# SwiGLU up projections with both halves of x as one 512-column operand

**Profiler page.** How to read it: one execution, slowest core, us unless ns; L and a number is a source line. 1 busy time by engine, 2 the same in 40 slices (tenths; PEclk the granted TensorE clock), 3 DMA queues, 4 the chain that set the end, 5 groups by cost and what they waited for, 6 DMA issues and landing times.

```text
span 1152.8 us, 20369 instructions
## 1 busy us (share of the span) xinstructions
PE 1087.1 (94%) x8602; PEld 989.5 (86%) x8602; DVE 686.1 (60%) x789; ACT 542.1 (47%) x577; POOL 165.9 (14%) x148
## 2 busy tenths in 40 slices
PE   5999899999979999998999998999999899999986
PEld 5978787989879999878999986889887799998875
DVE  6757555767667778445445434478876645454354
ACT  5484133534456666336554333535743554444352
POOL 1000371000002211001212301050000112221000
PEclk8999999999989999998999999899999999999989
DMA  8534123526455555544655555545433556555540
GB/s 264 184 114 158 60 76 111 180 91 215 146 164 184 182 182 183 185 155 148 186 184 186 188 189 180 186 133 169 158 110 110 176 172 187 183 187 188 193 146 36
DMA packets 125295, 185.29 MB, mean 161 GB/s; under 512 B 3184, under 2 KB 96672, under 8 KB 125232
## 3 DMA queue, kind: packets, MB, share of 16 engines
q1 hardware_dynamic: 123264, 177.73, 46.7%
q0 software_dynamic: 1968, 6.65, 1.7%
HBM read 183.31 MB, written 1.05 MB: 160 GB/s over the span
## 4 chain that ended last, share of the span: by engine, by line
PE 83%; DVE 10%; ACT 3%; issue 2%; POOL 1%; DMA 1%; SPq 0%; DVEq 0%; POOLq 0%; ACTq 0%
PE bank L571 42%; PE bank L597 28%; PE bank L647 4%; DVE w_lo L1492 3%; PE bank L780 2%; ACT w_hi L1139 1%; DVE xbc_f L2031 1%; DVE x_lo L1536 1%; PE bank L1101 1%; DMA w_raw<-in_w_in 1%; ACT xn L1175 1%; POOL norm_s L466 1%; PE bank L697 0%; PE bank L999 0%; PE bank L1121 0%
## 5 line engine op out<-in xcount | busy, mean ns | idle before, releaser
L1492 DVE TENSOR_TENSOR w_lo<-w_raw,w_hi 128x2048 fp32r<-128x2048 f32 x167 | 395.5, 2375 | 270.9 <-ACT w_hi L1139 270.7
L571 PE MATMUL bank<-x_hi,w_hi 128*128 128x256 f32 x1392 | 397.4, 286 | 9.6 <-DVE x_lo L1536 8.4
L571 PE MATMUL bank<-x_lo,w_hi 128*128 128x256 f32 x1392 | 396.1, 285 | 0.0
L571 PE MATMUL bank<-x_hi,w_lo 128*128 128x256 f32 x1392 | 395.3, 284 | 0.0
L1139 ACT ACTIVATE w_hi<-w_raw 128x2048 fp32r<-128x2048 f32 x167 | 318.5, 1917 | 141.3 <-DMA w_raw<-in_ffn_w_down 87.7
L571 PEld LDWEIGHTS bank<-x_hi,w_hi 128*128 128x128 f32 x1392 | 267.1, 192 | 11.7 <-issue 6.6
L571 PEld LDWEIGHTS bank<-x_hi,w_lo 128*128 128x128 f32 x1392 | 266.8, 192 | 0.0
L571 PEld LDWEIGHTS bank<-x_lo,w_hi 128*128 128x128 f32 x1392 | 266.1, 191 | 0.0
L597 PE MATMUL bank<-w_hi,x_hi 128*128 128x512 f32 x224 | 94.1, 420 | 4.3 <-DVE x_lo L1536 4.3
L597 PE MATMUL bank<-w_lo,x_hi 128*128 128x512 f32 x224 | 91.4, 408 | 0.0
L597 PE MATMUL bank<-w_hi,x_lo 128*128 128x512 f32 x224 | 90.8, 405 | 0.0
(11 more groups left out here) (414 smaller groups left out, 1326.6 us busy)
## 6 DMA issues: line engine op xcount, KB each, us to landing
w_raw<-in_w_in SPq DMA_DIRECT2D x45, 1024.0 KB, 5.1
w_raw<-in_ffn_w_up SPq DMA_DIRECT2D x44, 1024.0 KB, 5.1
w_raw<-in_ffn_w_down SPq DMA_DIRECT2D x33, 1024.0 KB, 4.9
w_raw<-in_ffn_w_gate SPq DMA_DIRECT2D x22, 1024.0 KB, 5.1
w_raw<-in_w_out SPq DMA_DIRECT2D x12, 1024.0 KB, 4.9
w_raw<-in_w_branch_ret SPq DMA_DIRECT2D x4, 1024.0 KB, 5.0
w_raw<-in_ple_w_gate SPq DMA_DIRECT2D x4, 1024.0 KB, 5.0
w_raw<-in_w_branch_rw SPq DMA_DIRECT2D x2, 1024.0 KB, 5.1
```

The source lines that it names most:

```text
L571: mm = pe.matmul(dst, w[:, w_slot, c0:c0 + P], x, start=(first and n == 0), stop=(last and n == 2))
L1492: dve.tensor_tensor(w_lo[:, u % RING, :], w_raw[:, u % RING, :], w_hi[:, u % RING, :], ALU.subtract).then_inc(lo_split, 1)
```

**Timings so far.**

| Part of the profile | Busy, or mean of one |
|---|---|
| TensorE | 1087.1 us (94%) |
| VectorE | 686.1 us (60%) |
| ScalarE | 542.1 us (47%) |
| GpSimd | 165.9 us (14%) |
| VectorE, one split w_lo (line 1492) | 2375 ns, x167 |
| ScalarE, one split w_hi (line 1139) | 1917 ns, x167 |
| ScalarE, one Silu of 128x512 (line 1371) | 599 ns |
| ScalarE, one table load at line 1371 | 1283 ns, 5 for 10 Silu |
| VectorE, one product of 128x512 (line 1922) | 687 ns |
| TensorE in the stretch 530 to 650 us (first up stage) | 120.00 of 120 us, clock 1.00 |

**Task.**

```python
def swiglu(x, w_gate, w_up, w_down):
    return (jax.nn.silu(x @ w_gate) * (x @ w_up)) @ w_down
...
h = h + 0.5 * swiglu(rmsnorm(h, ffn1_norm[i]), ffn1_w_gate[i], ffn1_w_up[i], ffn1_w_down[i])
...
h = h + 0.5 * swiglu(rmsnorm(h, ffn2_norm[i]), ffn2_w_gate[i], ffn2_w_up[i], ffn2_w_down[i])
gate = jax.nn.sigmoid(rmsnorm(h, ple_norm[i]) @ ple_w_gate[i] + ple_b_gate[i])
h = h + gate * (p[i] @ ple_w_proj[i])
return rmsnorm(h, final_norm)
```

**Patch.** In both SwiGLU up projections x_hi and x_lo lie side by side in one tile. A matmul with w_hi moves both, 512 columns, and a second one with w_lo moves x_hi, 256 columns. A unit fills two banks, and four units in turn use all eight. VectorE adds the two halves of each bank into an SBUF tile by a reduction; Silu and the product read and write SBUF. The down projections of the two blocks accumulate in banks 0 to 3, the norms behind them transpose into banks 4 to 7, and the PLE projection takes banks 0 to 3.

```diff
-        x_hi = sb("x_hi", [P, KD, T], F32R)
-        x_lo = sb("x_lo", [P, KD, T], F32R)
+        x_both = sb("x_both", [P, KD, 2, T], F32R)
+        x_hi, x_lo = x_both[:, :, 0, :], x_both[:, :, 1, :]
...
+            def unit_b(u, it, banks, ready=None):
+
+                pe.wait_ge(lo_split, at(u + 1, it, 4))
+                for c in range(2):
+                    for k in range(KD):
+                        if ready and c == 0:
+                            ready(k)
+                        o = k * 256 + c * P
+                        both = (pb[banks[c]][:, :], w_hi[:, u % RING, o:o + P], x_both[:, k, :, :])
+                        low = (pb[banks[c]][:, 0:T], w_lo[:, u % RING, o:o + P], x_hi[:, k, :])
+                        for n, (dst, w, x) in enumerate((low, both) if k else (both, low)):
+                            mm = pe.matmul(dst, w, x, start=(k == 0 and n == 0), stop=(k == KD - 1 and n == 1))
+                mm.then_inc(unit_used, 1)
...
+            OUT_FFN = ((0, 1), (2, 3))
+
+            def out_rows(name, ktotal, x_h, x_l, ready=None, first=0, banks=OUT):
...
-            def norm(n):
-
-                if n == 5:
-                    pe.wait_ge(S("ple_proj"), 4)
+            def norm(n, first_bank=0):
+
                 for m in range(NHALF):
                     for k in range(KD):
                         if k % 4 == 0:
                             pe.wait_ge(S("norm_xn"), 4 * n + 2 * m + k // 4 + 1)
-                        tr = pe.transpose(pb[k // 2][:, k % 2 * T + m * P:k % 2 * T + (m + 1) * P],
+                        tr = pe.transpose(pb[first_bank + k // 2][:, k % 2 * T + m * P:k % 2 * T + (m + 1) * P],
...
+            UP_BANKS = ((4, 5), (6, 7), (0, 1), (2, 3))
+
+            def up_both(name, n):
+
+                def body(j, it):
+                    pe.wait_ge(S(name + "_sum"), at(j + 1, it, 4))
+                    if name == "ffn2" and j == 2 * PAIRS - 2:
+                        pe.wait_ge(S("ffn2_sum"), j + 2)
                         pe.wait_ge(S("ple_small"), 64)
                         for k in range(2):
                             for m in range(NHALF):
-                                tr = pe.transpose(pb[4][:, k * T + m * P:k * T + (m + 1) * P],
+                                tr = pe.transpose(pb[6][:, k * T + m * P:k * T + (m + 1) * P],
                                                   p_rm[:, m, k * P:(k + 1) * P], ident)
                         tr.then_inc(S("ple_tr"), 1)
-                    pe.wait_ge(S(taken_val if j % 2 else taken_gate), at(j // 2 + 1, it, 2))
-                    unit_t(FIRST[name] + j, it, 8, x_hi, x_lo, (j % 4,), ready=None if j else normed(n))
+                    if name == "ffn2" and j == 2 * PAIRS - 1:
+                        pe.wait_ge(S("ple_lo"), 1)
+                    unit_b(FIRST[name + "_up"] + j, it, UP_BANKS[j % 4], ready=None if j else normed(n))
...
-            up_pairs("ffn1_up", "ffn1_gfree", "ffn1_hid", 2)
-            out_rows("ffn1_down", KF, h_hi, h_lo, ready=hidden_ready("ffn1"))
-
-            norm(3)
+            up_both("ffn1", 2)
+            pe.wait_ge(S("ffn1_sum"), 2 * PAIRS + 2)
+            out_rows("ffn1_down", KF, h_hi, h_lo, ready=hidden_ready("ffn1"), banks=OUT_FFN)
+
+            norm(3, first_bank=4)
...
-            up_pairs("ffn2_up", "ffn2_gfree", "ffn2_hid", 4)
-
+            up_both("ffn2", 4)
+
+            pe.wait_ge(S("ffn2_sum"), 2 * PAIRS + 2)
             u = FIRST["ple_proj"]
             pe.wait_ge(lo_split, u + 1)
-            pe.wait_ge(S("ple_lo"), 1)
             for m in range(NHALF):
-                pe.wait_ge(S("ffn2_hid"), 2 + PAIRS - 1 + m)
                 for k in range(2):
                     for c in range(2):
                         for n, (x, w) in enumerate(((p_hi, w_hi), (p_hi, w_lo), (p_lo, w_hi))):
                             o = k * D + c * 512
-                            mm = pe.matmul(pb[2 - 2 * m + c][:, :], x[:, k, m * P:(m + 1) * P],
+                            mm = pe.matmul(pb[2 * m + c][:, :], x[:, k, m * P:(m + 1) * P],
                                            w[:, u % RING, o:o + 512], start=(k == 0 and n == 0),
                                            stop=(k == 1 and n == 2))
             mm.then_inc(unit_used, 1)
-            out_rows("ffn2_down", KF, h_hi, h_lo, ready=hidden_ready("ffn2"))
-
-            norm(5)
+            pe.wait_ge(S("ple_proj"), 4)
+            out_rows("ffn2_down", KF, h_hi, h_lo, ready=hidden_ready("ffn2"), banks=OUT_FFN)
+
+            norm(5, first_bank=4)
+            pe.wait_ge(S("norm_lo"), 48)
             out_rows("ple_gate", 8, x_hi, x_lo, ready=lambda j: pe.wait_ge(S("norm_lo"), 42 + 2 * j))
...
             def swiglu_gate(name):
-                act.sem_inc(S(name + "_gfree"), 2)
 
                 def body(j, it):
                     if name == "ffn2" and j == 2 * PAIRS - 2:
                         act.wait_ge(S("ple_tr"), 1)
-                        act.activation(p_hi[:, :, :], bank(4, 2), ACT.Copy).then_inc(S("ple_hi"), 1)
+                        act.activation(p_hi[:, :, :], bank(6, 2), ACT.Copy).then_inc(S("ple_hi"), 1)
                     if j % 2:
                         return
-                    b = j // 2 % 2
-                    act.wait_ge(unit_used, at(FIRST[name + "_up"] + j + 1, it, 4))
-                    act.wait_ge(S(name + "_hid"), at(j // 2 + 1, it, 2))
-                    act.activation(gate[:, b, :], pb[j % 4][:, :], ACT.Silu).then_inc(S(name + "_gfree"), 1)
+                    act.wait_ge(S(name + "_sum"), at(j + 5, it, 4))
+                    act.activation(gate[:, j // 2 % 2, :], gate[:, j // 2 % 2, :],
+                                   ACT.Silu).then_inc(S(name + "_gate"), 1)
                 in_step(name + "_up", body)
                 if name == "ffn2":
                     ahead(FIRST["ple_proj"])
                     act.wait_ge(unit_used, FIRST["ffn2_down"])
                     for m in range(NHALF):
                         for c in range(2):
-                            act.activation(proj[:, m, c * 512:(c + 1) * 512], pb[2 - 2 * m + c][:, :],
+                            act.activation(proj[:, m, c * 512:(c + 1) * 512], pb[2 * m + c][:, :],
...
             def swiglu_mul(name):
                 dve.sem_inc(S(name + "_hid"), 2)
+                dve.sem_inc(S(name + "_sum"), 4)
 
                 def body(j, it):
                     if name == "ffn2" and j == 2 * PAIRS - 2:
                         dve.wait_ge(S("ple_hi"), 1)
-                        dve.tensor_tensor(p_lo[:, :, :], bank(4, 2), p_hi[:, :, :], ALU.subtract).then_inc(S("ple_lo"), 1)
-                    if j % 2 == 0:
-                        return
-                    b = j // 2 % 2
+                        dve.tensor_tensor(p_lo[:, :, :], bank(6, 2), p_hi[:, :, :], ALU.subtract).then_inc(S("ple_lo"), 1)
+                    b, first = j // 2 % 2, (4, 6, 0, 2)[j % 4]
                     dve.wait_ge(unit_used, at(FIRST[name + "_up"] + j + 1, it, 4))
-                    dve.wait_ge(S(name + "_gfree"), at(j // 2 + 3, it, 2))
-                    dve.wait_ge(S(name + "_hlo"), at(j // 2 + 1, it, 2))
-                    dve.tensor_tensor(hid[:, b, :], pb[j % 4][:, :], gate[:, b, :],
-                                      ALU.mult).then_inc(S(name + "_hid"), 1)
+                    if j % 2:
+                        dve.wait_ge(S(name + "_hlo"), at(j // 2 + 1, it, 2))
+                    for c in range(2):
+                        ins = dve.tensor_reduce((hid if j % 2 else gate)[:, b, c * T:(c + 1) * T],
+                                                pb[first + c][:, :].rearrange("p (h n) -> p n h", h=2), AX_X, ALU.add)
+                    ins.then_inc(S(name + "_sum"), 1)
+                    if j % 2:
+                        dve.wait_ge(S(name + "_sum"), at(j + 5, it, 4))
+                        dve.wait_ge(S(name + "_gate"), at(j // 2 + 1, it, 2))
+                        dve.tensor_tensor(hid[:, b, :], hid[:, b, :], gate[:, b, :],
+                                          ALU.mult).then_inc(S(name + "_hid"), 1)
                 in_step(name + "_up", body)
                 if name == "ffn2":
                     ahead(FIRST["ple_proj"])
                 run_ahead(name + "_down", 1)
 
-            def add_out(n, scale):
+            def add_out(n, scale, first_bank=4):
...
-            norm(5, "ple", add_out(5, 0.5))
+            norm(5, "ple", add_out(5, 0.5, 0), banks=(4, 5, 6, 7))
```

More of the change, by code:

```diff
@@ L629, in _ @@
             OUT = ((4, 5), (6, 7))
-            def out_rows(name, ktotal, x_h, x_l, ready=None, first=0):
+            OUT_FFN = ((0, 1), (2, 3))
+            def out_rows(name, ktotal, x_h, x_l, ready=None, first=0, banks=OUT):
                 units = dict(STREAM)[name]
@@ L637, in out_rows @@
                         ready(j)
-                    unit_r(FIRST[name] + j, None, 2, 2 * j, ktotal, x_h, x_l, OUT)
+                    unit_r(FIRST[name] + j, None, 2, 2 * j, ktotal, x_h, x_l, banks)
```

(24 more changed lines are left out.)

**Forecast.** The prediction took TensorE as the bound where the change acts: 6.3 us gained in the up stages, less two new waits of 2.3 us each, left 1.7 us of gain. It predicted 1154 us, range 1147 to 1166.

**Outcome.** Run time stayed within half a per cent, up by 0.21%.

The kernel became slower by a fifth of a per cent: 1159.62 us in the median of 20 executions (1157.35 to 1162.18) against 1157.57 us for 20 of the kernel before, a ratio of 1.0021 with a 95% interval of 1.0013 to 1.0029. The profiled execution took 1162.04 us; its span is 1159.9 us, its mean granted clock 0.964.

What follows compares the result with a forecast made beforehand.

Steps and rivals of the forecast that it cites:

- 9 ns a tile, 6.3 us: SwiGLU up stages: a tile costs TensorE 348.6 ns instead of 357.6, one matmul start saved; 6.3 us gained over 44 units.
- VectorE's ring of sums and splits keeps TensorE's pace: Up stages: a pair of units costs 11.2 us on average, as much as TensorE's 32 x 348.6 ns; no stall, or a microsecond.
- The down projection waits for the projection's copies, 2.3 us: Second SwiGLU's down projection: it takes the PLE projection's banks, so TensorE stands still during ScalarE's copies, some 2.3 us.
- The PLE gate waits for all eight x_lo, 2.3 us: PLE gate's start: its matmuls wait for all eight x_lo parts, until 1119.37 instead of 1117.08, another 2.3 us.
- two new waits give most of it back: Second down projection and PLE gate: waits of 2.3 us each reduce the 6.3 us gain to 1.7 us.

**Why the prediction was wrong.**

The main cause: the wide operand gained 7 us on TensorE, and four new waits of TensorE, with a lower clock behind some of them, took back 9. With all of those waits removed and the operand, the sums and the eight banks left in, the kernel took 1150.46 us, against 1157.47 us before and 1159.62 us with the change as made. The forecast was 1154 us, 1.7 us of gain from the 1155.16 us that the kernel before took in the median of three executions; it came out 2.1 us slower by the medians of twenty each (1157.57 and 1159.62 us), with the whole interval of the ratio above 1.

- **"9 ns a tile, 6.3 us": right in mechanism, a little small.** A tile of three 256-column matmuls took 357.6 ns, one of a 512- and a 256-column matmul 347.9. The columns are the same; one matmul a tile is saved, and two of 256 columns took 238.4 ns where one of 512 took 229.4 in the kernel before. 704 tiles give 6.8 us, and the kernel without the waits shows 7.0 by the medians and in the length of its up stages.
- **"VectorE's ring of sums and splits keeps TensorE's pace": right.** A pair of units took 11.12 us on VectorE, TensorE's own 11.13; a reduction took 0.68 us. No matmul in the stages waited for a split. Behind the first pair VectorE had 0.18 to 0.99 us to spare before each reduction of a gate unit. A reduction slower by more than that would probably have cost time, but no run tried one.
- **"The down projection waits for the projection's copies, 2.3 us": right in the wait, but not the whole price.** TensorE stood for 2.15 us. What the step missed is what may follow: 0.6 us after it started again the clock fell to half, for 3.35 us, which is 1.7 us of work lost. With the projection in the other banks the kernel took 1155.17 us, 4.5 us less. The Trainium skill, page "TensorE: Matmul & The Clock Gate", section "What's actually happening", says that the clock follows how busy the engine has lately been; the traces fit that, with a granted clock of 0.68 behind the wait in two of the three profiled executions that have it, and 1.00 in the third and in all three that do not.
- **"The PLE gate waits for all eight x_lo, 2.3 us": right.** Its first matmul came 3.28 us after the first x_lo instead of 0.93. With the gate in banks 0 to 3 it was 0.93 again and the kernel took 1157.24 us, 2.4 us less.
- **The step that failed: "two new waits give most of it back".** There are others, one at the start of each up stage, and the sum had no term for them. TensorE may write its first bank pair only once VectorE has credited it. Before the change ScalarE gave that credit behind its eight x_hi instructions; now VectorE gives it behind its eight x_lo instructions, whose waits end later. So the waits for the first two x_lo parts alone, still in the code, no longer decide. The last x_lo waits for the last x_hi, which ended at 526.68 us in the first stage, and the first matmul came at 527.11. That is 2.58 us after the first x_lo instead of 1.02, in both stages: 3.1 us. With the credits ahead of the norm the kernel took 1156.61 us, 3.0 us less. In the traces the price is higher: by their 128th matmul the two stages lie 4.6 us behind those of the kernel with the credits ahead of the norm. The low clock at the start of a stage lasted longer behind the late start, with a granted clock of 0.64 and 0.73 in the first 8 us against 0.78 and 0.79.

By the timings the sum is -7.0 (operand) + 3.0 (credits) + 4.5 (projection and clock) + 2.4 (gate) = +2.9 us, against 2.1 us measured; each of the four terms is uncertain by some 2 us. The forecast had -6.3 + 2.3 + 2.3 = -1.7. What it lacked is the credits and the clock.

What stays open: how much of the 4.5 us is the clock. The 2.15 us of idle time are shown; by the two ratios the excess over them is some 2 us give or take 1.7, which hardly stands clear of zero, and the clock fell only in some of the profiled executions. The same holds for the credits: 3.1 us of idle time are shown, and whether the clock behind them adds nothing, as the medians say, or 1.5 us, as the traces say, lies within the uncertainty.

**What to carry to other kernels.**

When a change moves a buffer's evacuation to another engine, the initial credits of its semaphore move with it: look at where in the new engine's program they are given, and at what stands ahead of them, as at a wait of its own. A bank plan is priced at its seams: for each first write into a bank ask who read it last and how late that reader is; here two choices of banks and the place of one credit were worth more (9.2 us) than the matmul change itself (7.0 us). And a gap of 2 us in a stream of matmuls should be priced with a stretch at half clock behind it as a possibility: behind 2.15 us it came in two of three profiled executions here, and lasted 3.35 us in the one followed above.

**What was not expected of the hardware.**

The half-clock stretches are not of one length, and that moves single executions by microseconds. The PLE gate's start ran at half clock for 6.1 us in the kernel before (1117.08 to 1123.22) and for 3.0 us in the kernel that gives the credits ahead of the norm (1122.03 to 1125.04). In stretches that the change does not touch, the kernel after lost a net 0.9 us between 720 and 777 us and 1.6 us between 870 and 890 us against the kernel before. Two windows of the kernel after there (us, busy us of PE, PEld, DVE, ACT and POOL with their counts, granted clock, DMA share, GB/s):

```profile
745.00:752.00 7.00, 7.00 (x47) 7.00 (x47) 3.73 (x10) 4.44 (x4) 0.72 (x1) 0.71 0.46 150
...
870.00:890.00 20.00, 17.77 (x80) 14.52 (x80) 11.68 (x15) 3.89 (x9) 1.01 (x1) 0.83 0.28 102
```

The granted clock of the kernel before was 0.95 and 0.91 in the same two windows. So 2.5 of the 7.1 us between the two profiled executions lie where the change does nothing, while the medians differ by 2.1 us: a gain of this size is read from medians of several executions and not from two spans.

The pace at full clock had two values. A tile took 347.5 ns through eight of the ten up stages that were profiled with the wide operand, and 350.0 ns through the other two, which were the second up stage of the kernel after and of the one with the projection in the other banks. No run shows why.

GpSimd's instructions took longer beside a split of weights on VectorE. In the two blocks a cast of 128x512 on GpSimd took 0.61 us, but 2.49 to 2.70 us where it ran beside a split for 2 us; the subtraction behind it took 1.26 to 1.31 us, and 3.12 to 3.37 us beside a split. The fast ones ran beside a split for less than 0.5 us, but for one. In the kernel before, 13 of the 22 subtractions were slow and no cast; in the kernel after, 14 of the 22 casts and 8 subtractions. A cast and its subtraction together took 3.0 us before and 3.8 us after. That one causes the other is read from the times alone; no run moved the splits. It cost nothing here: no wait of TensorE ended on GpSimd's casts or subtractions.
